# The last two tiles in column pieces, another Newton form, and the final waits split

## The edit

Tiles 0 and 1 open with seven of eight chunks of tile 0 and of half of tile 1, ahead of the last chunk of tile 0; a square root without use follows the first tile's sum. Tile 6 is added, squared and scaled in two column pieces, tile 7 in three (512, 256, 256), the last with a PSUM tile of its own. The Newton form starts from the reciprocal of v, which doesn't need the root. SyncE waits for all loads after the store of tile 3; at the end it waits only for what it has not waited for.

```diff
--- before.py
+++ after.py
@@ -101,8 +101,15 @@
         self._mark(tok, reads, writes)
         return tok
 
+    def wait_loads(self, eng):
+        kn = self.known[eng]
+        waits = [(("d", n), v) for n, v in self.dcnt.items() if n[0] not in "oy" and kn.get(("d", n), 0) < v]
+        kn.update(waits)
+        self.q[eng].append((None, waits, None, 0))
+
     def final_wait(self, eng):
-        waits = [(("d", n), v) for n, v in self.dcnt.items() if v > 0]
+        kn = self.known[eng]
+        waits = [(("d", n), v) for n, v in self.dcnt.items() if v > 0 and kn.get(("d", n), 0) < v]
         self.q[eng].append((None, waits, None, 0))
 
     def _sem(self, s):
@@ -184,7 +191,7 @@
         NXN = 4
         XN = [sbt("xn%d" % i, [128, 1024], F32) for i in range(NXN)]
         stat = sbt("stat", [128, 3, 8], F32)
-        nwt = sbt("nwt", [128, 32], F32)
+        nwt = sbt("nwt", [128, 64], F32)
         T1 = [sbt("t1_%d" % i, [128, TP], F32) for i in range(2)]
         T2 = [sbt("t2_%d" % i, [128, TP], F32) for i in range(2)]
         T3 = [sbt("t3_%d" % i, [128, TP], F32) for i in range(2)]
@@ -889,91 +896,130 @@
                                                          op0=ALU.mult, op1=ALU.mult),
                  reads=[bb, bnwt[q], bfg], writes=[bb])
 
-        def root_a(v, y, bv, by):
-            P.op("act", lambda e: e.activation(out=y, in_=v, func=AF.Sqrt), reads=bv, writes=[by])
-
-        def root_b(v, y, t, bv, by):
-            P.op("dve", lambda e: e.reciprocal(out=y, in_=y), reads=[by], writes=[by])
-            P.op("dve", lambda e: e.scalar_tensor_tensor(out=t, in0=y, scalar=v, in1=y, op0=ALU.mult, op1=ALU.mult),
-                 reads=[by] + bv, writes=[by])
-            P.op("dve", lambda e: e.tensor_scalar(out=t, in0=t, scalar1=-0.5, scalar2=1.5, op0=ALU.mult, op1=ALU.add),
-                 reads=[by], writes=[by])
-            P.op("dve", lambda e: e.tensor_tensor(out=y, in0=y, in1=t, op=ALU.mult), reads=[by], writes=[by])
-
-        def tail_fs(p, t):
+        bpc = {}
+
+        def piece(t, zb, n, c0, c1, bz):
+            buf, bb, _ = tile_of(NPASS - 1, t)
+            bpc[t, n] = Buf("pc%d_%d" % (t, n)), Buf("pq%d_%d" % (t, n))
+            P.op("dve", lambda e: e.tensor_tensor(out=buf[:, c0:c1], in0=Z[zb][:, c0:c1], in1=buf[:, c0:c1], op=ALU.add),
+                 reads=[bz, bb], writes=[bpc[t, n][0]])
+            col = closing(t, n)
+            P.op("act", lambda e: e.activation(out=junk[:, c0:c1], in_=buf[:, c0:c1], func=AF.Square, accum_out=col),
+                 reads=[bpc[t, n][0]], writes=[bjunk, bpc[t, n][1]])
+
+        def closing(t, n):
+            at = 32 + 12 * (t - 6) + n
+            return nwt[:, at:at + 1]
+
+        bcl = {(t, n): Buf("cl%d_%d" % (t, n)) for t in (6, 7) for n in range(12)}
+
+        def small(t, fn, ins, out):
+            P.op("dve", fn, reads=[bcl[t, n] for n in ins], writes=[bcl[t, out]])
+
+        def part_sum(t, n):
+            a, b = closing(t, n - 1 if n else 0), closing(t, n)
+            P.op("dve", lambda e: e.tensor_scalar(out=b, in0=b, scalar1=1.0 / D, scalar2=a if n else EPS,
+                                                  op0=ALU.mult, op1=ALU.add),
+                 reads=[bpc[t, n][1]] + ([bcl[t, n - 1]] if n else []), writes=[bcl[t, n]])
+
+        V_, S_, W_, H_, Q_, R_, Y_ = 2, 3, 4, 5, 6, 7, 8
+
+        def root_front(t, n):
+            v, s, w, h = [closing(t, i) for i in (n, S_, W_, H_)]
+            P.op("act", lambda e: e.activation(out=s, in_=v, func=AF.Sqrt), reads=[bcl[t, n]], writes=[bcl[t, S_]])
+            small(t, lambda e: e.reciprocal(out=w, in_=v), [n], W_)
+            small(t, lambda e: e.tensor_scalar(out=h, in0=w, scalar1=-0.5, scalar2=None, op0=ALU.mult), [W_], H_)
+
+        def root_back(t):
+            s, w, h, q, r, y = [closing(t, i) for i in (S_, W_, H_, Q_, R_, Y_)]
+            small(t, lambda e: e.scalar_tensor_tensor(out=q, in0=s, scalar=h, in1=s, op0=ALU.mult, op1=ALU.mult),
+                  [S_, H_], Q_)
+            small(t, lambda e: e.tensor_tensor(out=r, in0=s, in1=w, op=ALU.mult), [S_, W_], R_)
+            small(t, lambda e: e.scalar_tensor_tensor(out=y, in0=q, scalar=1.5, in1=r, op0=ALU.add, op1=ALU.mult),
+                  [Q_, R_], Y_)
+
+        def scale_cols(t, n, c0, c1):
+            buf, bb, _ = tile_of(NPASS - 1, t)
+            y = closing(t, Y_)
+            P.op("dve", lambda e: e.scalar_tensor_tensor(out=buf[:, c0:c1], in0=buf[:, c0:c1], scalar=y,
+                                                         in1=fgbc[:, c0:c1], op0=ALU.mult, op1=ALU.mult),
+                 reads=[bcl[t, Y_], bfg] + [bpc[t, m][1] for m in n], writes=[bpc[t, m][0] for m in n])
+
+        def wo_mm(zb, t, c0, c1, ks):
+            def run(e):
+                ins = None
+                for k in ks:
+                    ins = e.matmul(Z[zb][:, c0:c1], mg[:, k, t * 128:(t + 1) * 128], wo[:, k, c0:c1],
+                                   start=(k == 0), stop=(k == 7))
+                return ins
+            return run
+
+        def both(a, b):
+            def run(e):
+                a(e)
+                return b(e)
+            return run
+
+        def tail_add(p, t, zb):
             buf, bb, _ = tile_of(p, t)
-            q = t % 2
-            ss, y = nwt[:, 16 + 8 * q:17 + 8 * q], nwt[:, 17 + 8 * q:18 + 8 * q]
-            P.op("act", lambda e: e.activation(out=junk[:], in_=buf[:], func=AF.Square, accum_out=ss),
-                 reads=[bb], writes=[bjunk, bnwp[q]])
...
-            P.dma("sp", "yh0", lambda e: e.dma_start(out=y_d[r0:r0 + 128, cols[0]], in_=buf[:, cols[0]]), reads=[bh[0]])
-            P.dma("act", "yh1", lambda e: e.dma_start(out=y_d[r0:r0 + 128, cols[1]], in_=buf[:, cols[1]]), reads=[bh[1]])
+            P.op("dve", lambda e: e.tensor_tensor(out=buf[:], in0=Z[zb][:], in1=buf[:], op=ALU.add),
+                 reads=[bZ[zb], bb], writes=[bb])
+
+        def tail_open(p):
+            za, zb = next_z(), next_z()
+            lo, hi = (0, 512), (512, 1024)
+            P.op("pe", both(wo_mm(za, 0, *lo, range(7)), wo_mm(za, 0, *hi, range(7))), reads=bmg[0:7] + bwo,
+                 writes=[bZ[za]])
+            P.op("pe", wo_mm(zb, 1, *lo, range(7)), reads=bmg[0:7] + bwo, writes=[bZ[zb]])
+            P.op("pe", both(wo_mm(za, 0, *lo, [7]), wo_mm(za, 0, *hi, [7])), reads=bmg + bwo, writes=[bZ[za]])
+            P.op("pe", both(wo_mm(zb, 1, *lo, [7]), wo_mm(zb, 1, *hi, range(8))), reads=bmg + bwo, writes=[bZ[zb]])
+            tail_add(p, 0, za)
+            tail_fa(p, 0)
+            P.op("act", lambda e: e.activation(out=nwt[:, 60:61], in_=invc[:, 0:1], func=AF.Sqrt), reads=[bconst],
+                 writes=[Buf("dry")])
+            tail_add(p, 1, zb)
+
+        def tail_close(p):
+            z6, z7, z8 = next_z(), next_z(), next_z()
+            b6 = [bZ[z6], Buf("z6h")]
+            b7 = [bZ[z7], Buf("z7h")]
+            P.op("pe", wo_mm(z6, 6, 0, 512, range(8)), reads=bmg + bwo, writes=[b6[0]])
+            P.op("pe", wo_mm(z6, 6, 512, 1024, range(8)), reads=bmg + bwo + [b6[0]], writes=[b6[1]])
+            P.op("pe", wo_mm(z7, 7, 0, 512, range(8)), reads=bmg + bwo, writes=[b7[0]])
+            P.op("pe", wo_mm(z7, 7, 512, 768, range(8)), reads=bmg + bwo + [b7[0]], writes=[b7[1]])
+            P.op("pe", wo_mm(z8, 7, 768, 1024, range(8)), reads=bmg + bwo, writes=[bZ[z8]])
+            piece(6, z6, 0, 0, 512, b6[0])
+            piece(6, z6, 1, 512, 1024, b6[1])
+            tail_fb(p, 5)
+            tail_store(p, 5)
+            part_sum(6, 0)
+            part_sum(6, 1)
+            root_front(6, 1)
+            piece(7, z7, 0, 0, 512, b7[0])
+            root_back(6)
+            piece(7, z7, 1, 512, 768, b7[1])
+            piece(7, z8, 2, 768, 1024, bZ[z8])
+            buf7 = tile_of(p, 7)[0]
+            g7 = T1[0][:, 0:512]
+            P.op("dve", lambda e: e.tensor_tensor(out=g7, in0=buf7[:, 0:512], in1=fgbc[:, 0:512], op=ALU.mult),
+                 reads=[bpc[7, 0][0], bfg], writes=[bT1[0]])
+            part_sum(7, 0)
+            scale_cols(6, [0], 0, 512)
+            part_sum(7, 1)
+            part_sum(7, 2)
+            root_front(7, 2)
+            scale_cols(6, [1], 512, 1024)
+            root_back(7)
+            scale_cols(7, [1, 2], 512, 1024)
+            y = closing(7, Y_)
+            P.op("act", lambda e: e.activation(out=buf7[:, 0:512], in_=g7, func=AF.Copy, scale=y),
+                 reads=[bT1[0], bcl[7, Y_]], writes=[bpc[7, 0][0]])
+            rows = [slice(p * TP + t * 128, p * TP + t * 128 + 128) for t in range(8)]
+            buf6 = tile_of(p, 6)[0]
+            P.dma("sp", "y6", lambda e: e.dma_start(out=y_d[rows[6], :], in_=buf6[:]), reads=[bpc[6, 0][0], bpc[6, 1][0]])
+            P.dma("sp", "y7", lambda e: e.dma_start(out=y_d[rows[7], 512:1024], in_=buf7[:, 512:1024]),
+                  reads=[bpc[7, 1][0], bpc[7, 2][0]])
```

(27 more changed lines are left out.)

## The computation

```python
def rmsnorm(x, g):
    r = lax.rsqrt(jnp.mean(xf * xf, axis=-1, keepdims=True) + RMS_EPS)
    return (xf * r).astype(x.dtype) * g
...
    h = rmsnorm(x, norm_g[l]) * (1.0 + scale[:, None, :]) + shift[:, None, :]
    z = h @ w_in[l] + b_in[l]                                     # (B, S, IN_WIDTH)
    a_v, a_g, b_B, b_C, b_v, b_g, m_a, m_b = split_cols(z)
    y_a = multiscale_pool_residual(a_v, pool_w[l]) * pool_scale[l] * jax.nn.silu(a_g)
    o_a = y_a @ w_out_a[l]                                        # (B, S, D)
    y_b = b_B * causal_depthwise_conv(b_C * b_v, conv_w[l], conv_b[l]) * jax.nn.silu(b_g)
    o_b = y_b @ w_out_b[l]                                        # (B, S, D)
    merged = jax.nn.sigmoid(m_a) * o_a + jax.nn.sigmoid(m_b) * o_b
    x = x + gate[:, None, :] * (merged @ w_o[l])
return rmsnorm(x, final_g)
```

## The kernel as it stood

| | |
|---|---|
| median of 3 runs | 2509.56 us |
| profiled execution, its own time | 2505.99 us |
| its span, slowest core (all cores 2500.6 to 2504.3) | 2504.3 us |
| TensorE busy | 2457.2 us, 98% of the span |
| VectorE busy | 1295.0 us, 52% |
| ScalarE busy | 739.0 us, 30% |
| chain that ended last | PE 95%, DVE 2%, DMA 1%, issue 1% |

### Profiler output for the unedited kernel

One profiled execution on the slowest core, in us unless ns is written; L12 is line 12 of the kernel. 1 busy time (PEld: TensorE's weight loads), 2 busy tenths in 40 slices (PEclk: granted clock), 3 DMA queues, 4 the chain that ended last, 5 costly groups with the idle time before them and its releaser, 6 DMA issues.

```text
span 2504.0 us, 32744 instructions; the slowest of 8 cores (2500.6 to 2504.3 us)
## 1 busy us (share of the span) xinstructions
PE 2457.2 (98%) x11552; PEld 1119.2 (45%) x11552; DVE 1295.0 (52%) x1421; ACT 739.0 (30%) x795; POOL 179.1 (7%) x230
## 2 busy tenths in 40 slices
PE   5999999999999999999999999999999999999997
PEld 2444444444444444444444444444444444444443
DVE  4655445653557444664356644556345663456524
ACT  3224233322333223332233322333233332222212
POOL 2112110010000100010000010001000010000000
PEclk9999999999999999999999999999999999999999
DMA  9969965467334842345324483244533356223341
GB/s 243 190 132 217 216 136 144 137 159 195 106 108 128 202 138 85 118 139 182 104 86 121 136 215 105 83 134 149 170 96 94 122 153 188 81 79 115 110 139 68
DMA packets 149791, 345.70 MB, mean 138 GB/s; under 512 B 17656, under 2 KB 17784, under 8 KB 149632
## 3 DMA queue, kind: packets, MB, share of 16 engines
q1 hardware_dynamic: 117952, 284.01, 36.9%
q0 software_dynamic: 20880, 40.38, 10.7%
q10 hardware_dynamic: 10800, 19.23, 2.1%
HBM read 329.36 MB, written 54.56 MB: 153 GB/s over the span
## 4 chain that ended last, share of the span: by engine, by line
PE 95%; DVE 2%; DMA 1%; issue 1%; ACT 0%; POOL 0%; SPq 0%; DVEq 0%; ACTq 0%; POOLq 0%
PE ps_z L387 86%; PE ps_z L865 9%; DMA sb_t<-x 1%; DMA sb_rb<-rs 0%; DMA rs<-sb_stat 0%; PE ps_z L535 0%; DVE sb_sa L775 0%; PE ps_z L588 0%; DVE sb_sb L775 0%; DVE sb_u L781 0%; PE ps_z L519 0%; POOL sb_stat L418 0%; PE ps_z L628 0%; SPq L427 0%; DVE sb_yb L503 0%
## 5 line engine op out<-in xcount | busy, mean ns | idle before, releaser
L387 PE MATMUL ps_z<-sb_hT,sb_wsl 128*128 128x512 bf16 x8000 | 1756.7, 379 | 2.7 <-DVE sb_t L736 1.6
L387 PEld LDWEIGHTS ps_z<-sb_hT,sb_wsl 128*128 128x128 bf16 x8000 | 782.7, 98 | 946.2 <-issue 3.7
L830 DVE TENSOR_TENSOR sb_t<-ps_z,sb_t 128x1024 f32<-128x1024 f32 x64 | 78.3, 1224 | 342.6 <-ACT sb_t L827 339.6
L387 PE MATMUL ps_z<-sb_ya,sb_wsl 128*128 128x512 bf16 x1024 | 231.3, 379 | 0.4 <-DVE sb_t L818 0.4
L387 PE MATMUL ps_z<-sb_yb,sb_wsl 128*128 128x512 bf16 x1024 | 231.5, 379 | 0.0
L865 PE MATMUL ps_z<-sb_wo,sb_mg 128*128 128x512 bf16 x1008 | 227.0, 379 | 1.0 <-DVE sb_mg L838 1.0
L418 POOL TENSOR_TENSOR sb_nwt<-sb_nwt,sb_mhalf 128x1 f32<-128x1 f32 x62 | 76.2, 1229 | 1904.6 <-DVE sb_nwt L415 1049.5
L719 DVE SCALAR_TENSOR_TENSOR sb_v<-ps_z,sb_cvec,sb_t 128x1024 f32<-128x1024 f32 x64 | 82.2, 1284 | 223.2 <-PE ps_z L387 220.9
L818 DVE TENSOR_TENSOR sb_t<-ps_z,sb_t 128x1024 f32<-128x1024 f32 x64 | 78.4, 1224 | 191.2 <-ACT sb_t L815 185.5
L827 ACT ACTIVATE sb_t<-ps_z,sb_cvec 128x1024 f32<-128x1024 f32 x64 | 71.4, 1115 | 346.5 <-PE ps_z L387 340.7
L726 ACT ACTIVATE sb_t<-ps_z,sb_cvec 128x1024 f32<-128x1024 f32 x64 | 71.3, 1115 | 321.1 <-PE ps_z L387 321.1
(11 more groups left out here) (116 smaller groups left out, 1338.1 us busy)
## 6 DMA issues: line engine op xcount, KB each, us to landing
sb_wsl<-wb SPq DMA_DIRECT2D x528, 256.0 KB, 2.7
sb_xn<-x SPq DMA_DIRECT2D x64, 512.0 KB, 7.1
y<-sb_xn SPq DMA_DIRECT2D x60, 512.0 KB, 3.1
sb_xt<-x SPq DMA_DIRECT2D x56, 512.0 KB, 6.0
sb_xf<-xT SPq DMA_DIRECT2D x56, 512.0 KB, 5.7
sb_wsl<-ws POOLq DMA_DIRECT2D x104, 256.0 KB, 7.9
wb<-sb_wsl ACTq DMA_DIRECT2D x72, 256.0 KB, 5.1
sb_wo<-wo POOLq DMA_DIRECT2D x32, 256.0 KB, 16.5
```

What stands on the lines that cost most here:

```text
L387: ins = e.matmul(Z[zb][:, sblk * 512:(sblk + 1) * 512], w[:, k, :], src[:, k, sblk * 512:(sblk + 1) * 512], start=(k == 0), stop=(k == 7))
L830: P.op("dve", lambda e: e.tensor_tensor(out=t2[:], in0=Z[zob][:], in1=t2[:], op=ALU.mult), reads=[bZ[zob], bT2[ti]], writes=[bT2[ti]])
```

## A guess before measuring

Work before the last 40 us was taken as TensorE-bound, the closing as set by VectorE, then the landing: 2496.36 + 2.6 + about 0.35 gives 2499.3 against 2504.3, gain 5.0 us. Forecast 2504.8 us, range 2503.6 to 2506.4.

## On the chip

Change in run time: -0.18%.

The changed kernel takes 2505.39 us against 2510.15 us in the runs taken side by side, both medians of 22 runs. The ratio is 0.9982 with a 95% interval of 0.9975 to 0.9989, which is 2.8 to 6.3 us of 2510: faster, but whether by more or by less than 0.2% stays open. Both medians include runs that a slower chip state lengthened; without these they are 2505.17 and 2510.10 us, 4.9 us apart, and the ratio compares the undisturbed runs alone.

A forecast was written before the change was run, and what follows sets the result against it.

The forecast's parts named there:

- about 90 waits would move: SyncE's 106 closing waits: about 90 run after the store of tile 3, 4.8 us at no cost; some nine remain.
- The filling of TensorE's wait for the last merge chunk: Before tile 0 finishes: seven matmuls of tile 1 fill TensorE's idle 1.05 us; later tiles arrive about 1.05 us earlier.
- VectorE would get tile 0 later: At the opening: tile 0 some 0.45 us later, but 0.6 us slack per tile lets VectorE catch up by tile 3.
- The closing chain: VectorE's work from tile 5's statistic to the last scaling: ends near 2496.3, last stores about 2.1 us earlier.
- the term of its sum that was too small: Landing of the last store after its issue at 2496.36: 2.6 us, then about 0.35 for last waits and finish.
- The table load of the square root: Inside the old closing chain, between tile 5's statistic at 2487.32 and the last ScalarE product at 2498.45: 1.28 us.

The follow-up runs named there:

- all six kernels of the table: Kernel before, 39.06 us; it with split waits alone, 35.83; changed kernel, 33.93; it with old closing, 34.49, old opening, 35.19, one list of waits, 37.08.

## Looking back

### Why the prediction came out right, and where its terms were off

The main cause of the gain is the list of waits at the end. In the kernel before, SyncE ran 106 waits after its last store, one every 53 ns, from 2498.4 to 2504.0 us of a 2504.3 us span, and the data of the last store had landed at 2501.1 on that core. Nearly all of the waits were for loads that had ended long before; an instruction that has nothing to wait for still takes its turn. With the waits for loads moved forward and nothing else changed, the cores ended 3.23 us earlier (median of the eight, counted from the start of VectorE's last merge product), with their stores issued at the same moments; with the one list put back into the changed kernel they ended 3.15 us later. The whole gain within a core is 5.13 us, from 39.06 to 33.93 us behind that product, so the waits are some 60% of it. Taken out of the changed kernel one at a time, the split waits, the new opening (order of tiles 0 and 1) and the new closing (tiles 6 and 7) cost 3.15, 1.26 and 0.56 us at the end, 4.97 of the 5.13 us.

The prediction said that about 90 waits would move and nine remain. Nine remained; 57 moved, and 40 vanished because SyncE had already waited for those values. This changed nothing in the sum. The 57 took from 2482.9 to 2486.0 us, and the next store was issued at 2486.10 where its data was ready at 2485.86: at most 0.24 us late, on a store that nothing waits for.

The filling of TensorE's wait for the last merge chunk was put at 1.05 us, the idle time that the profile prints. With the old order of tiles 0 and 1 put back, stores came 1.21 us later. The missing 0.16 us is, by the rows, the drain of the pipeline: a matmul is busy 0.379 us, but one follows another every 0.216 us (14 in a row took 3.19 us), so an engine that stops pays the difference of 0.163 us on top of the printed idle time. That VectorE would get tile 0 later (0.45 us predicted, 0.31 measured), catch up, and then pass the earlier start on in full was right: tiles 3 to 5 came 1.2 us earlier.

The closing chain was laid out row by row to end at 2496.3 us and ended at 2496.03; the last store, put at 2496.36, was issued at 2496.10. Its earlier last store was worth less than it seemed. With the old closing of tiles 6 and 7 put back the last store came 1.05 us later, but the first of the two 0.60 us and the end only 0.56 us. Before, the two stores of tile 7 were issued 0.48 us apart, and the second landed 2.2 us after its issue (2.2 to 2.4 over the cores, seen in the old kernel with only its waits moved). Now they are issued within 0.03 us of each other, and the slower one landed after 2.8 us. On core 4 the DMA engines moved some 386 GB/s while these two were in flight, no more than the 410 GB/s of the store of tile 6 alone, so the two share one rate, and by these runs it is the first issue and the 512 KB of the pair that count: from the first issue to the end it is 3.01 us with the stores apart (35.83 - 32.82), 3.06 with the old closing put back (34.49 - 31.43) and 3.10 us together (33.93 - 30.83). The store of tile 6, issued 1.29 us earlier, hardly holds them up: the rate drops to 222 GB/s near 2497.0, where its 512 KB end and those of the pair begin. The prediction used 2.6 us from the last issue, the term of its sum that was too small, by 0.2 us. That it came this close is luck: the 2.6 was read from the kernel before, where the store of ScalarE took 2.6 us on four cores and 3.2 on the other four, and without the long list the same store at the same spacing took 2.2. In the two kernels with the long list each core also fetched one packet of instructions (0.01 MB) among the last stores, in the others none; that this held the store back was not tested. In the Trainium skill, the page DMA: Bandwidth & Descriptors, section Anatomy of one DMA — SWDGE (gpsimd) path, gives a fit for another issue path, about 2.0 us plus the bytes at 436 GB/s. For the pair that would be an estimate of 3.2 us; the trace has 2.8, and the trace decides.

The table load of the square root, 1.28 us, which the prediction named as part of the old chain, looked like a prize and cost 0.45 us. It ran beside two adds that VectorE had to do in any case: with the load VectorE's reciprocal, which needs the root, started 1.65 us after the first of these adds, and 1.20 us after it in the changed kernel with the old closing put back, where the table is already loaded. The Trainium skill, ScalarE: Activation LUTs, section What ACT_TABLE_LOAD costs, gives 1283 ns for the load and 1380 ns of draining, 2.66 us per switch. The first figure agrees with the row; of the second no cost was seen, since in the changed kernel the load started 0.02 us after the instruction ahead of it ended (2470.02 + 0.19 = 2470.21, load at 2470.23), and the root 0.01 us after the load (2470.23 + 1.28 = 2471.51, root at 2471.52).

The prediction was 2504.8 us and the measurement 2505.39. Laid together, the terms gave an end of 2499.3 us where the old one was at 2504.3; on the same core, with the last merge product at the same moment, it came at 2499.2. In part this is luck, for the two halves were off and cancelled. By the prediction's sum the waits were worth 2.8 us (2504.3 less 2498.53 + 2.6 + 0.35) and the earlier stores 2.2 us (2498.53 - 2496.36); measured, the waits gave 3.23 us, as the stores landed sooner without the list, and all the rest gave 1.90 us (35.83 - 33.93).

The timed gain is 4.5 us by the ratio (0.9982 of 2510.15) and 4.9 us between the medians of the runs that the ratio compares (2510.10 and 2505.17), so 0.2 to 0.6 us less than the 5.1 us within a core. The interval of 2.8 to 6.3 us holds both. The metric takes the slowest of eight cores, and in one execution these reached the last merge product anywhere from 2461.95 to 2468.90 us, so some of this difference may come from before the changed part; that part was not settled.

### What to carry to other kernels

Count the instructions that the engines still run between the last store's issue and the end, those of the engine that issues the DMAs too: a list of satisfied waits has a price per wait (53 ns here), and it belongs where that engine is idle. When two stores close a kernel, look at the first issue and the bytes of both; bringing the second one forward to the first gave little here. When an end is compared on eight cores that drift by more than the gain, count from the last point where both kernels do the same work.

### What the runs showed that was not expected

The idle time that the profile prints for TensorE understates a stop by the drain of one matmul: 1.05 us printed, 1.21 us gained. The landing of a store is no constant either: ScalarE's last store of 256 KB took 2.6 or 3.2 us while SyncE ran its list of 106 waits, and 2.2 to 2.4 us at the same spacing without the list. And the stage is very regular: in all six kernels of the table the last store of all eight cores was issued within 0.02 us of the same distance from the last merge product, while the ends of a run spread by up to 0.5 us as soon as the landing of the data, and not the list of waits, set them (35.05 to 35.57 us with the old opening, 37.06 to 37.13 us with the one list).
